# One expert's gate and up products for all tokens during the routing, and first-batch weights placed by halves of experts

### What is the reference?

```python
def hier_moe(x, norm_g, w_grp, b_grp, w_exp, b_exp, w_gate, w_up, w_down):
    h = rms_norm(x, norm_g).reshape(-1, D_MODEL)                      # 256 x 1024
    grp_logits = (h @ w_grp).astype(jnp.float32) + b_grp
    ...
    # top group of 4, then the top 2 of its 8 experts
    expert_id = g_sel[:, None] * EXPERTS_PER_GROUP + top_i
    comb = (jax.nn.one_hot(expert_id, N_EXPERTS) * wts[..., None]).sum(axis=1)
    def step(acc, params):
        wg, wu, wd, c = params          # 1024x256, 1024x256, 256x1024
        y = (jax.nn.silu(h @ wg) * (h @ wu)) @ wd
        return acc + c[:, None] * y, None
    acc, _ = lax.scan(step, jnp.zeros_like(h), (w_gate, w_up, w_down, comb.T))
    return x + acc.reshape(shp)
```

### What does the change do?

The fourth expert of the first batch (`DENSE`) no longer goes through the gathering for gate and up. TensorE multiplies all 256 tokens with its gate and up weights: five of eight input chunks ahead of the counts, three behind them, two products of 128x512 for each chunk. ScalarE scales the transposed tokens for it, ScalarE and VectorE make its hidden rows, and a product with the one-hot matrix picks its 32 rows out (`gather_dense`) just ahead of the first batch. The idle products around are five fewer ahead of the counts and two in place of five behind. The first batch's gate and up weights lie by halves of experts: a place holds four chunks of one expert, and comes free with `halves_used`. Loads into the places of the dense expert are asked for during the routing; unit 11 of the second batch is asked for earlier, unit 10 after the dense products; the other six places wait for the first half or the end of the first batch's gate and up.

```diff
+DENSE = GROUPS - 1
+DENSE_EARLY = 5
+ROUTED = DENSE * TILE
-WARM_NORM, WARM_CHOICE, WARM_PLACES = (2, 0, 1, 0), 5, 5
+WARM_NORM, WARM_PLACES = (2, 0, 1, 0), 2
...
@@ SyncE
-            def load_chunk(l, i):
...
+            def load_half(l, i):
+
+                e, h = i // 2, i % 2
+                dst = ring[:, slot_of(U_MOE[l] + i), :].rearrange("p (c k n) -> p c k n", c=2, k=KD // 2)
                 for c, w in enumerate((moe_w_gate, moe_w_up)):
...
+                    src = w[l, e].rearrange("(p k) n -> p k n", k=KD)[:, h * KD // 2:(h + 1) * KD // 2]
+                    sp.dma_start(dst[:, c], src).then_inc(moe_landed[l][i], 16)
...
-                        for j in (2, 3, 4, 5):
+                        for j in (2, 3, 4, 5, 11):
                             second(j)
...
-                sp.wait_ge(rt_full, 2 * l + 1)
+                sp.wait_ge(halves_used[l], 1)
+                second(2 * DENSE)
+                sp.wait_ge(halves_used[l], 2)
+                second(2 * DENSE + 1)
                 second(10)
-                second(11)
...
-                for i in (6, 7):
-                    chunk_of_place(i)
-                    second(i)
-                for i in range(6):
-                    chunk_of_place(i)
-                    load_expert(l, i, 0, 2 * GROUPS + part(i)[0])
+                for h in range(2):
+                    sp.wait_ge(*((gu_full[l], 1) if h else (halves_used[l], 3)))
+                    for i in range(h, 2 * DENSE, 2):
+                        load_expert(l, i, 0, 2 * GROUPS + part(i)[0])
@@ TensorE
-                keep_warm(WARM_CHOICE, 7)
+                def dense_chunk(k):
+                    pe.wait_ge(dense_in, KD * l + k + 1)
+                    for t in range(NT):
+                        last = T.matmul(bank[4 + t][:], xT[:, k, t * P:(t + 1) * P], unit_half(DENSE, k),
+                                        start=(k == 0), stop=(k == KD - 1))
+                    if k % (KD // 2) == KD // 2 - 1:
+                        last.then_inc(halves_used[l], 1)
+
+                pe.wait_ge(moe_landed[l][2 * DENSE], 64)
+                for k in range(DENSE_EARLY):
+                    dense_chunk(k)
                 pe.wait_ge(rt_mask, l + 1)
...
+                for k in range(DENSE_EARLY, KD):
+                    dense_chunk(k)
+
+                def gather_dense():
+
+                    for t in range(NT):
+                        pe.wait_ge(dense_ready, NT * l + t + 1)
+                        last = T.matmul(bank[6][ROUTED:P, 0:FF], oneh[:, t, ROUTED:P], dense_sig[t], start=(t == 0),
+                                        stop=(t == NT - 1))
+                    last.then_inc(dense_gathered, 1)
...
-                        for g in range(GROUPS):
+                        for g in range(DENSE if first else GROUPS):
...
-                        if first and k < KD - 1:
-                            last.then_inc(chunk_used[l], 1)
+                        if first and k == KD // 2 - 1:
+                            last.then_inc(halves_used[l], 1)
...
                 turn_gathered(0)
+                gather_dense()
                 batch(0, 0, first=True)
@@ ScalarE
+                for k in range(KD):
+                    A.mul(xT[:, k, :], xT[:, k, :], g_col[:, 2 * l + 1, k:k + 1]).then_inc(dense_in, 1)
...
+                def dense_sigmoid():
+
+                    act.wait_ge(halves_used[l], 2)
+                    for t in range(NT):
+                        A.activation(dense_sig[t], bank[4 + t][:, 0:FF], ACT.Exp, scale=neg_rstd[:, t:t + 1]).then_inc(dense_act, 1)
...
@@ VectorE
+                def dense_hidden():
...
                 onehots(0, chain, first=True)
+                dense_hidden()
                 inputs(0)
```

More of the change, by code:

```diff
@@ L71 @@
 SIDE = (0, 1, 2, 3, 4, 5, 2 * GROUPS, 2 * GROUPS + 1, 2 * GROUPS + 2, 2 * GROUPS + 3)
-CHUNK_PLACE = (6, 7, 0, 1, 2, 3, 4, 5)
+DENSE = GROUPS - 1
+DENSE_EARLY = 5
+ROUTED = DENSE * TILE
 SLOPES = [2.0 ** -(h + 1) for h in range(8)]
@@ L321, in program @@
         yb = xg
+        dense_sig = [combT.rearrange("p t q -> p (t q)"), hidT.rearrange("p k q -> p (k q)")]
+        dense_gu = [xt[:, 2 * t:2 * t + 2, :].rearrange("p k q -> p (k q)") for t in range(NT)]
         halves_m = hidT.rearrange("p k q -> p (k q)")
@@ L451, in program @@
         gt_full, xt_ready = two("gathered_turned"), two("inputs_ready")
-        chunk_used = two("first_batch_chunks_used")
+        halves_used = two("first_batch_unit_halves_used")
+        dense_in, dense_act, dense_ready = sem("dense_inputs_scaled"), sem("dense_sigmoid_ready"), sem("dense_hidden_ready")
+        dense_gathered, dense_moved = sem("dense_hidden_gathered"), sem("dense_hidden_in_place")
         gu_full, en_ready, hid_ready = two("gate_up_full"), two("exp_ready"), two("hidden_ready")
@@ L627, in expert @@
                 return w[one].rearrange("o p k n -> p (o k) n")
-            def load_chunk(l, i):
-                k = CHUNK_PLACE.index(i)
-                dst = ring[:, slot_of(U_MOE[l] + i), :].rearrange("p (g c n) -> p g c n", g=GROUPS, c=2)
+            def load_half(l, i):
+                e, h = i // 2, i % 2
+                dst = ring[:, slot_of(U_MOE[l] + i), :].rearrange("p (c k n) -> p c k n", c=2, k=KD // 2)
                 for c, w in enumerate((moe_w_gate, moe_w_up)):
-                    src = w[l, 0:GROUPS].rearrange("e (p k) n -> p k e n", k=KD)[:, k]
-                    sp.dma_start(dst[:, :, c, :], src).then_inc(moe_landed[l][i], 16)
+                    src = w[l, e].rearrange("(p k) n -> p k n", k=KD)[:, h * KD // 2:(h + 1) * KD // 2]
+                    sp.dma_start(dst[:, c], src).then_inc(moe_landed[l][i], 16)
             def part(i):
@@ L691, in moe_units @@
                     if i < KD:
-                        load_chunk(l, i)
+                        load_half(l, i)
                     else:
@@ L695, in moe_units @@
                 assert early and late
-                sp.wait_ge(rt_full, 2 * l + 1)
+                sp.wait_ge(halves_used[l], 1)
+                second(2 * DENSE)
+                sp.wait_ge(halves_used[l], 2)
+                second(2 * DENSE + 1)
                 second(10)
-                second(11)
-                def chunk_of_place(i):
-                    k = CHUNK_PLACE.index(i)
-                    sp.wait_ge(*((chunk_used[l], k + 1) if k < KD - 1 else (gu_full[l], 1)))
-                for i in (6, 7):
-                    chunk_of_place(i)
-                    second(i)
-                for i in range(6):
-                    chunk_of_place(i)
-                    load_expert(l, i, 0, 2 * GROUPS + part(i)[0])
+                for h in range(2):
+                    sp.wait_ge(*((gu_full[l], 1) if h else (halves_used[l], 3)))
+                    for i in range(h, 2 * DENSE, 2):
+                        load_expert(l, i, 0, 2 * GROUPS + part(i)[0])
                 batch_units(l, 2, 0, own(2), (8, 9, 10, 11, 6, 7))
@@ L1209, in moe, with unit_half @@
                     sum_tile(2 * l + 1, t)
-                keep_warm(WARM_CHOICE, 7)
+                def unit_half(g, k):
+                    w = ring[:, slot_of(U_MOE[l] + 2 * g + k * 2 // KD), :]
+                    return w.rearrange("p (c k n) -> p c k n", c=2, k=KD // 2)[:, :, k % (KD // 2), :]
+                def dense_chunk(k):
[8 more added lines that the diff above has]
+                    dense_chunk(k)
                 pe.wait_ge(rt_mask, l + 1)
@@ L1290, in batch @@
                             pe.wait_ge(xt_ready[l], 2 * b + k // 4 + 1)
-                        if first:
-                            there(CHUNK_PLACE[k], p, odd)
                         if final and k == LATE_K:
                             pe.wait_ge(last_chunks, 16 * 2 * GROUPS * (l + 1))
-                        for g in range(GROUPS):
-                            if k == 0 and not first:
+                        for g in range(DENSE if first else GROUPS):
+                            if k == 0:
                                 there(2 * g, p, odd)
@@ L1302, in batch @@
                             if first:
-                                w = ring[:, slot_of(U_MOE[l] + CHUNK_PLACE[k]), :].rearrange("p (g c) -> p g c", g=GROUPS)[:, g, :]
+                                w = unit_half(g, k)
                             last = T.matmul(bank[0][g * TILE:(g + 1) * TILE, :], xt[:, k, g * TILE:(g + 1) * TILE], w,
                                             start=(k == 0), stop=(k == KD - 1))
-                        if first and k < KD - 1:
-                            last.then_inc(chunk_used[l], 1)
+                        if first and k == KD // 2 - 1:
+                            last.then_inc(halves_used[l], 1)
                     last.then_inc(gu_full[l], 1)
@@ L1323, in batch @@
                     pe.wait_ge(hid_ready[l], b + 1)
+                    if first:
+                        pe.wait_ge(dense_moved, l + 1)
                     pe.wait_ge(ct_ready[l], b + 1)
```

(52 more changed lines are left out.)

### Where does the old version spend its time?

One profiled execution on the slowest core, in us unless ns is written; L12 is line 12 of the kernel. 1 busy time (PEld: TensorE's weight loads), 2 busy tenths in 40 slices (PEclk: granted clock), 3 DMA queues, 4 the chain that ended last, 5 costly groups with the idle time before them and its releaser, 6 DMA issues.

```text
span 720.4 us, 10236 instructions
## 1 busy us (share of the span) xinstructions
PE 652.0 (91%) x3639; PEld 343.2 (48%) x3639; DVE 227.0 (32%) x733; ACT 176.0 (24%) x483; POOL 109.0 (15%) x181
## 2 busy tenths in 40 slices
PE   8999999999998879698999999999999996978796
PEld 6887654533333323133888886545433332313232
DVE  0036762651222012012222455652652122202012
ACT  3136651111101102011332344552021110102101
POOL 8200000222112202020820000000222210202100
PEclk9999999999999899899999999999999998989899
DMA  9797665979999999999999415265599999999996
GB/s 291 244 288 205 224 269 220 387 285 422 420 421 422 422 422 422 420 408 362 349 273 280 157 60 172 90 266 237 229 383 420 421 421 422 422 422 422 419 400 223
DMA packets 85561, 234.86 MB, mean 326 GB/s; under 512 B 16400, under 2 KB 57360, under 8 KB 66064
## 3 DMA queue, kind: packets, MB, share of 16 engines
q1 hardware_dynamic: 85520, 234.32, 86.1%
HBM read 233.25 MB, written 1.05 MB: 325 GB/s over the span
## 4 chain that ended last, share of the span: by engine, by line
PE 65%; DMA 19%; SPq 6%; DVE 5%; ACT 2%; issue 2%; POOL 0%; DVEq 0%; POOLq 0%
PE bank L995 19%; DMA ring<-in_moe_w_up_dram 17%; PE bank L1304 16%; PE bank L1154 8%; PE bank L1225 4%; PE bank L1355 3%; PE bank L1347 3%; SPq L655 3%; DMA arena<-in_moe_w_down_dram 3%; SPq L652 2%; PE bank L1059 2%; PE bank L918 2%; PE bank L1079 1%; PE bank L1233 1%; PE bank L1047 1%
## 5 line engine op out<-in xcount | busy, mean ns | idle before, releaser
L1304 PE MATMUL bank<-ring,arena 128*32 128x512 f32 x640 | 134.5, 665 | 29.0 <-DMA ring<-in_moe_w_up_dram 28.4
L995 PE MATMUL bank<-ring,h_transposed 128*128 128x256 f32 x640 | 142.2, 381 | 0.0
L995 PEld LDWEIGHTS bank<-ring,h_transposed 128*128 128x128 f32 x640 | 120.2, 190 | 19.2 <-issue 3.4
L1304 PEld LDWEIGHTS bank<-ring,arena 128*32 128x32 f32 x640 | 33.0, 121 | 94.9 <-issue 56.7
L1985 DVE COPY arena<-bank 128x256 f32<-128x256 f32 x16 | 6.8, 425 | 218.6 <-ACT arena L1590 218.6
L1304 PE MATMUL bank<-arena 128*32 128x512 f32 x384 | 62.9, 626 | 1.8 <-DMA arena<-in_moe_w_up_dram 1.8
L1590 ACT ACTIVATE arena<-bank 128x256 f32<-128x256 f32 x16 | 6.2, 384 | 229.5 <-PE bank L1304 229.5
L1355 PE MATMUL bank<-arena 128*128 128x512 f32 x112 | 51.8, 605 | 9.9 <-ACT arena L1606 9.9
L1154 PE MATMUL bank<-ring,o_transposed 128*128 128x512 f32 x128 | 59.5, 604 | 0.3 <-DVE o_transposed L1745 0.3
L1225 PE MATMUL bank<-x_res,arena 128*128 128x512 f32 x128 | 57.8, 594 | 0.3 <-DVE arena L1966 0.3
L840 POOL TENSOR_SCALAR arena<-iota_slots,arena 128x128 f32<-128x128 f32 x64 | 52.2, 827 | 3.4 <-POOL arena L836 3.0
(11 more groups left out here) (251 smaller groups left out, 818.3 us busy)
## 6 DMA issues: line engine op xcount, KB each, us to landing
ring<-in_moe_w_down_dram SPq DMA_DIRECT2D x32, 1024.0 KB, 19.3
ring<-in_moe_w_gate_dram SPq DMA_DIRECT2D x30, 1024.0 KB, 17.5
ring<-in_moe_w_up_dram SPq DMA_DIRECT2D x30, 1024.0 KB, 19.5
arena<-in_moe_w_gate_dram SPq DMA_DIRECT2D x18, 1024.0 KB, 17.4
arena<-in_moe_w_up_dram SPq DMA_DIRECT2D x18, 1024.0 KB, 19.6
ring<-in_od_w_in_dram SPq DMA_DIRECT2D x11, 1024.0 KB, 11.9
ring<-in_ev_w_in_dram SPq DMA_DIRECT2D x8, 1024.0 KB, 11.2
ring<-in_moe_w_gate_dram SPq DMA_DIRECT2D x16, 512.0 KB, 6.1
```

The lines of the kernel that those rows point to most:

```text
L995: return T.matmul(bank[units[0] % 2][:, t * UC:(t + 1) * UC], hT[:, k, t * P:(t + 1) * P], w[:, k, :], start=start, stop=(k == KD - 1), sk ...
L1304: last = T.matmul(bank[0][g * TILE:(g + 1) * TILE, :], xt[:, k, g * TILE:(g + 1) * TILE], w, start=(k == 0), stop=(k == KD - 1))
```

### How fast was the old version?

| what | value |
|---|---|
| median of three runs | 722.32 us |
| the profiled execution | 722.14 us, span 720.4 us |
| TensorE (PE) busy | 652.0 us, 91% |
| VectorE (DVE) busy | 227.0 us, 32% |
| ScalarE (ACT) busy | 176.0 us, 24% |
| DMA queue 1 | 234.32 MB, 86.1% of the 16 engines' span |

### Faster or slower?

New time over old: 1.0111, so slower.

The changed kernel takes 730.12 us, the median of four runs (729.77 to 730.99), against 722.42 us before. The ratio is 1.0111, with a 95% interval of 1.0097 to 1.0124: 7.7 us slower. The kernel before is timed anew beside each group of runs, so its median differs a little from place to place (722.42, 722.45, 722.84 us).

What follows compares the result with a forecast made beforehand. The prediction took each mixture as bound by its weight stream from the first batch on. First load 9.2 us later, less 5.0 us saved, loses 4.2 us a mixture, 8.4 us in both: 730.7 us, range 726.5 to 733.5 us.

Steps and rivals of the forecast that it cites:

- Each mixture goes at the pace of its weight stream, so a later resumption moves the end by as much: Both mixtures, from the first batch on: loads bind at 420 GB/s; TensorE has 21 us of work against 30 us of loading.
- Two units loaded ahead save 5.0 us in each mixture: Ahead of each mixture's hole: units 6 and 7 make 24 in place of 22, at 2.5 us a unit.
- The dense products fill more than the idle ones' time and bring TensorE 6.1 us late to the gathering: Before the first batch: 16 dense products take about 13.9 us; TensorE reaches the gathering at 147.5 in place of 141.38 us.
- The counts slip by 4 us, but this is not what holds the batch: In the routing: counts move from 135.5 to about 139.4 us, but places are still ready before TensorE.
- Picking the dense rows and the wait for four chunks put the first load 9.2 us later: At the resumption: picking adds about 0.5 us, four chunks take about 3.5 us; first load near 157.5 us.
- The larger pieces of the early loads gain nothing: Early loads ahead of the hole: larger pieces save no time, since the stream runs dry in the hole anyway.
- The way to the other side: Gathering slips by 1 us only, resumption 4.1 us late against 5.0 us saved: about 720.5 us; chance of faster 0.07.

### Why was the prediction right?

The forecast was 730.7 us (726.5 to 733.5), slower with a chance of 0.89; the kernel took 730.12 us, 7.7 us more than before. The main cause is that the weight stream of each mixture resumes 8.6 us later, and two units of 1 MB loaded ahead give back only about 5 us of it. The two parts of the delay were measured each by itself. With the placement by halves alone the kernel takes 728.27 us against 722.45 us: the first load then waits for half of the first batch's gate and up in place of an eighth, 2.9 us more. With 12 of the 16 dense products left out and four idle ones in their place, which gives TensorE the ten products of before, it takes 718.0 us in place of 730.12 us: the gathering then starts 5.9 us sooner.

- **Each mixture goes at the pace of its weight stream, so a later resumption moves the end by as much.** Right. With the placement by halves alone the first load is issued 2.88 us later in a mixture and the kernel takes 5.8 us more in two; the stream has no slack to take it up with, at 420 to 423 GB/s in mid-mixture in either kernel.
- **Two units loaded ahead save 5.0 us in each mixture.** Right, and near in size: with these units asked for only at the resumption, the kernel takes 739.79 us in place of 730.12 us, 4.8 us to a mixture, 2.42 us to a unit. By the Trainium skill, page "DMA: Bandwidth & Descriptors", section "Where 436 GB/s comes from", the HBM side binds loads from HBM to SBUF at some 358 GB/s to a core, though the same section puts a measured 425 GB/s near the fabric's rate of 435. By 358 GB/s a unit would be estimated at 2.9 us. This case's stream, with one core at work, holds 421 GB/s, near the higher figure, and the measured 2.42 us to a unit decides.
- **The dense products fill more than the idle ones' time and bring TensorE 6.1 us late to the gathering.** Right, as the sum of TensorE's work: 16 dense and two idle products in place of ten idle ones. The gathering starts 21.12 us after the routing's product where it started 15.20 us after it before (148.08 - 126.96; 141.38 - 126.18), 5.9 us late. The 16 products took 13.9 us as forecast (8.66 and 5.24 us), though twice the 7.06 us of eight products, from which the forecast worked, would be 14.1 us; and its written terms (130.7, 13.9, 1.3 and 1.8) come to 147.7 where it put 147.5 us. The counts took 1.0 us in place of its 1.3. Without the two idle products the kernel takes 726.87 us, 3.25 us less.
- **The counts slip by 4 us, but this is not what holds the batch.** Right. VectorE has the one-hot rows by 145.8 us, 2.3 us ahead of the gathering. The counts start 3.8 us late against the routing (140.10 - 126.96, less 135.52 - 126.18), and with three dense chunks ahead of them in place of five, 3.4 us of it come back and the kernel takes 729.81 us, 0.3 us from the changed kernel's median.
- **Picking the dense rows and the wait for four chunks put the first load 9.2 us later.** Mis-sized: it was 8.6 us, in three terms. The gathering was put 6.1 us late and was 5.9. The picking was put at 0.5 us and held nothing up: from the gathering to the batch's first product it is 5.84 us (153.92 - 148.08), against 5.87 us before (147.25 - 141.38). The wait for four chunks in place of one was put at some 2.5 us more (3.6 less 1.1) and was 2.7: the load follows the batch's first product by 3.85 us (157.77 - 153.92) where it followed by 1.12 us. With ten products on TensorE around the counts, too, the load comes no later with the picking and three experts in the batch (25.00 us after the routing's product) than with neither (25.07 us). So the loss in a mixture was put at 4.2 us and was 3.6 us by the issue times, and the sum of 8.4 us measured 7.7 us.
- **The larger pieces of the early loads gain nothing.** Right as far as seen: the kernel has 12,287 fewer packets (85,561 less 73,274), and the placement by halves alone, which has as few (73,273), takes the full 5.8 us of the later release all the same.
- **The way to the other side** was that the dense products fit into the idle ones' time. With only four dense products they do, and that kernel, whose result is incomplete, takes 718.0 us, 4.4 us faster than before the change. So the way was real but not open to the whole expert: 16 dense products of 0.87 us are 13.9 us, and the ten idle ones whose time they take are 8.7 us.

### What carries over to other kernels?

Where a stage is bound by a stream of loads, price a change by two numbers at the stream's hole: when the load that ends it is issued, and how many bytes are in by then. Idle products that keep TensorE busy in a wait are room only up to their own length; here the excess alone counted, and five or three of the dense chunks ahead of the counts gave the same time within 0.3 us. Where nothing behind it has slack, a coarser grain of release is paid in full each time the stream starts again (2.9 us in each of two mixtures here), however small it looks beside a stage of 200 us.

### What was not expected of the hardware?

Taking one of four experts out of the first batch hardly shortens its gate and up. With the weights placed by halves it takes 7.26 us with three experts side by side (153.92 to 161.18 us, with a last product of the picking in it) and 7.38 us with four; with four and the weights placed by chunk it took 7.07 us. The Trainium skill, page "TensorEngine Tiling (Array Packing)", section "Key Properties", has the tiles of the array work independently and in parallel; the trace agrees, as far as these times show it, and the dense expert's 13.9 us on TensorE remove about 0.1 us.

The early loads of the first batch's weights, two of 512 KB to a place, did not land sooner with longer pieces: the medians from issue to landing are 6.4 us (gate) and 7.8 us (up), against 6.1 and 7.1 us before, while the packets of the whole kernel fell by 12,287. With the placement by halves alone they are 6.5 and 7.9 us.
